# A grouped mixture of experts at the end of a two-block model: the largest group moved to the front, the small pairs set apart, the router's small steps interleaved

**Profile.** How to read it: one execution, slowest core, us unless ns; L and a number is a source line. 1 busy time by engine, 2 the same in 40 slices (tenths; PEclk the granted TensorE clock), 3 DMA queues, 4 the chain that set the end, 5 groups by cost and what they waited for, 6 DMA issues and landing times.

```text
span 1314.9 us, 18142 instructions
## 1 busy us (share of the span) xinstructions
PE 1269.0 (97%) x6642; PEld 1023.7 (78%) x6642; DVE 907.0 (69%) x1475; ACT 674.2 (51%) x919; POOL 167.2 (13%) x320
## 2 busy tenths in 40 slices
PE   8999999999999999999999999999979999999996
PEld 7876788888887877888888888887768888466885
DVE  5989787555566876786555568888679797335556
ACT  6656465444445468455444454584337675233453
POOL 0743110000000446010000000330130000000000
PEclk9999999999999999999999999999989999999998
DMA  8540346666564320436556555455169898897530
GB/s 301 189 160 33 99 152 224 198 191 191 190 172 164 120 97 2 135 122 199 186 189 191 192 154 190 164 189 192 36 279 420 309 375 312 366 382 300 200 129 32
DMA packets 120900, 254.00 MB, mean 193 GB/s; under 512 B 14950, under 2 KB 68348, under 8 KB 108540
## 3 DMA queue, kind: packets, MB, share of 16 engines
q1 hardware_dynamic: 120696, 253.01, 55.4%
q10 hardware_dynamic: 132, 0.03, 0.0%
HBM read 251.97 MB, written 1.05 MB: 192 GB/s over the span
## 4 chain that ended last, share of the span: by engine, by line
PE 80%; DVE 13%; ACT 3%; DMA 2%; issue 2%; ACTq 0%; SPq 0%; DVEq 0%
PE bank L2790 23%; PE bank L2792 22%; PE bank L2791 22%; DVE t_wlo L1714 3%; PE bank L2901 1%; PE bank L3508 1%; PE bank L2924 1%; PE bank L3437 1%; PE bank L2910 1%; PE bank L2935 1%; PE bank L3526 1%; PE bank L2957 1%; DVE t_wlo L1739 1%; PE bank L3031 1%; DMA t_raw<-in_ab_w_in 1%
## 5 line engine op out<-in xcount | busy, mean ns | idle before, releaser
L1714 DVE TENSOR_TENSOR t_wlo<-t_raw,t_whi 128x2048 fp32r<-128x2048 f32 (+2 forms) x137 | 303.0, 2223 | 104.5 <-ACT t_whi L1085 103.6
L2790 PE MATMUL bank<-t_whi,t_bhi 128*128 128x512 f32 (+1 forms) x768 | 300.6, 391 | 5.5 <-DVE t_blo L2059 3.5
L1085 ACT ACTIVATE t_whi<-t_raw 128x2048 fp32r<-128x2048 f32 (+2 forms) x143 | 261.8, 1841 | 75.4 <-PE bank L2792 68.1
L2792 PE MATMUL bank<-t_whi,t_blo 128*128 128x512 f32 (+1 forms) x768 | 293.4, 382 | 0.0
L2791 PE MATMUL bank<-t_wlo,t_bhi 128*128 128x512 f32 (+1 forms) x768 | 293.0, 382 | 0.0
L2790 PE MATMUL bank<-t_whi,t_ahi 128*128 128x512 f32 (+3 forms) x720 | 282.6, 393 | 5.6 <-issue 1.7
L2792 PE MATMUL bank<-t_whi,t_alo 128*128 128x512 f32 (+3 forms) x744 | 286.4, 385 | 0.0
L2791 PE MATMUL bank<-t_wlo,t_ahi 128*128 128x512 f32 (+3 forms) x720 | 276.9, 385 | 0.0
L2790 PEld LDWEIGHTS bank<-t_whi,t_bhi 128*128 128x128 f32 x768 | 144.9, 189 | 38.0 <-issue 5.0
L2792 PEld LDWEIGHTS bank<-t_whi,t_blo 128*128 128x128 f32 x768 | 144.7, 188 | 28.8
L2791 PEld LDWEIGHTS bank<-t_wlo,t_bhi 128*128 128x128 f32 x768 | 145.1, 189 | 25.7
(11 more groups left out here) (473 smaller groups left out, 1492.4 us busy)
## 6 DMA issues: line engine op xcount, KB each, us to landing
t_raw<-in_ffn_w_in SPq DMA_DIRECT2D x88, 512.0 KB, 4.7
t_raw<-in_ffn_w_out SPq DMA_DIRECT2D x22, 1024.0 KB, 4.9
t_raw<-in_w_in SPq DMA_DIRECT2D x18, 1024.0 KB, 5.1
t_raw<-in_exp_w_gate SPq DMA_DIRECT2D x16, 1024.0 KB, 7.9
t_feat<-in_exp_w_down SPq DMA_DIRECT2D x13, 1024.0 KB, 6.7
t_raw<-in_exp_w_down SPq DMA_DIRECT2D x13, 1024.0 KB, 7.1
t_memo<-in_exp_w_up SPq DMA_DIRECT2D x12, 1024.0 KB, 7.9
t_raw<-in_exp_w_up SPq DMA_DIRECT2D x11, 1024.0 KB, 9.1
```

What stands on the lines that cost most here:

```text
L1085: act.activation(whi[slot][:, 0:n], raw[slot][:, 0:n], ACT.Copy).then_inc(hi_done, 1)
L1714: dve.tensor_tensor(wlo[slot][:, 0:n], raw[slot][:, 0:n], whi[slot][:, 0:n].bitcast(F32), ALU.subtract).then_inc(lo_done, 1)
L2790: pe.matmul(dst, lhi, rhi_, start=start, stop=False)
L2792: return pe.matmul(dst, llo, rhi_, start=False, stop=stop)
```

**Timings so far.**

| what | value |
|---|---|
| median of 3 runs | 1317.94 us (1317.86 to 1319.6) |
| the profiled execution | 1316.63 us, of which its span is 1314.9 us |
| mean granted TensorE clock | 0.994 |
| PE, DVE, ACT, POOL busy | 97%, 69%, 51%, 13% |
| DMA engines busy, experts' stretch included | 55% of 16 engines |
| first expert matmul, last expert matmul | 972.88 us, 1302.1 us after the span's start |

**Task.**

```python
g_logits = xt @ rg_w + rg_b;  p_top, g_idx = top_k(softmax(g_logits), 1)      # 1 of 4 groups
e_logits = (xt @ re_w + re_b).reshape(-1, 4, 4)[token, g_idx]                 # its 4 experts
v, e_idx = top_k(e_logits, 2)                                                 # 2 of these 4
comb = softmax(v) * p_top, placed at the experts' columns
for e in range(16):
    y += comb[:, e:e+1] * ((silu(xt @ gate[e]) * (xt @ up[e])) @ down[e])     # 1024 -> 512 -> 1024
```

**Change tried.** The order of groups becomes: sets 0 and 1 are the two slot sets of the largest group, set 2 is still the smallest group, sets 3 and 4 are the second and third largest. The order of runs becomes: three "both" runs, one run for set 0 alone ("first"), pair 0, one single run, pair 1, seven single runs. Weight loads follow that order. `group_rows(0)` and `group_rows(1)` both stand ahead of the first run, then 8 idle matmuls (`idle_up(8)`); a second slot table (`more_slot_ids`) makes the second set of picks without waiting for GpSimd. The largest group's experts are now chosen by VectorE within its chain (`big_chosen`), where steps of two chains alternate so that fewer of them wait; SyncE reads an expert or group number only ahead of the first load that needs it. GpSimd prepares larger tables by single memsets (84 in place of 28) and takes over the last of the four `gained_of` multiplies (1, 1), which VectorE did at line 2739. In the runs, `expert_hidden` of ScalarE stands ahead of the fourth `expert_hi` of the up weights in the runs around the pairs, and ahead of the last `expert_hi` at the very end. Before the change the final run had a scatter of set 4 between its transposes and its down products; now nothing stands there. The core of the diff:

```diff
-PLACE = (1, 2, 3, 0, 0)
+PLACE = (0, 0, 3, 1, 2)
+STEPS = ([("both", k) for k in range(3)] + [("first", 3), ("pair", 0), ("single", 4), ("pair", 1)]
+         + [("single", k) for k in range(5, N_SPLIT)])
+        for t in range(len(STEPS) + 1):        # Experts.__init__: the order of the loads
+            if t < len(STEPS):
+                self.load("up", t)
+            if t:
+                self.load("down", t - 1)
 # SyncE, load_experts
-                groups = [nc.values_load(group_ids[0:1, l:l + 1], ...) for l in range(1, N_GRP)]
+                    if kind == "split" and run < PER_GRP:
+                        w = w[bass.ds(expert_id(run), 1)]
 # GpSimd
+            pool.wait_ge(slab_dve, N["out"][1].done_dve)
+            pool.tensor_tensor(*gained_of(1, 1), ALU.mult).then_inc(flag("moe_prepared"), 1)
 # VectorE, router
             dve.tensor_copy(slot_ids, SCB[0][:, 128:256])
+            dve.tensor_scalar(more_slot_ids, SCB[0][:, 128:256], float(P), None, ALU.add)
-            step(dve.tensor_reduce(twice, by_group, AX, ALU.add))
-            step(dve.scalar_tensor_tensor(out=sort_key, ...))
-            step(dve.tensor_tensor(more, wide(sort_key, 1), wide(sort_key, 2), ALU.is_gt))
-            step(dve.tensor_reduce(place, more, AX, ALU.add))
...
+            dve.tensor_reduce(twice, by_group, AX, ALU.add)
             step(dve.tensor_reduce(least_n, by_group, AX, ALU.min))
+            dve.tensor_tensor(more, wide(twice, 1), wide(twice, 2), ALU.is_gt)
             step(dve.tensor_tensor(least..., ALU.is_equal))
+            dve.tensor_reduce(place, more, AX, ALU.add)
             step(dve.tensor_tensor(USE_OF, HOT12, ...))
+            dve.tensor_tensor(AT, wide(place, 1), wide(index, 2), ALU.is_equal)
             step(dve.tensor_reduce(uses, USE_OF, AX, ALU.add))
+            dve.tensor_tensor(big_least..., AT[:, 0, :]..., ALU.mult)
             step(dve.tensor_tensor(SPLIT[:, :, 0:N_GRP], ghot, ...))
             dve.tensor_tensor(SPLIT[:, :, N_GRP:2 * N_GRP], ...).then_inc(flag("to_count"), 1)
+            step(dve.tensor_tensor(turned_to, turn_to, big_least..., ALU.mult))
+            step(dve.tensor_reduce(big_i, turned_to, AX, ALU.add))
+            dve.tensor_copy(big_experts, big_i).then_inc(flag("big_chosen"), 1)
-            step(dve.tensor_tensor(*gained_of(1, 1), ALU.mult))
             pick_slots(0)
+            pick_slots(1)
 # ScalarE, experts(): step P0 + 1 (single run 4), then P1 and P1 + 1 (run 5)
+                up_hi(4, (2,))
+                expert_hidden(P0)
+                up_hi(4, (3,))
...
+                up_hi(5, (1, 2))
+                expert_hidden(P1)
+                up_hi(5, (3,))
+                expert_tanh(P1 + 1)
+                up_hi(6, range(3))
+                act.wait_ge(direct_used, E.pair_down(1) + 4)
+                group_out(2)
+                expert_hidden(P1 + 1)
+                up_hi(6, (3,))
...
+                    expert_hi(E.down(k - 1))        # steps P1 + 3 to the end
+                    expert_hidden(t - 1)
+                    if t < len(STEPS):
+                        expert_tanh(t)
+                    expert_hi(E.down(k - 1) + 1)
 # TensorE
             rank_tokens()
             group_rows(0)
+            group_rows(1)
+            idle_up(8)
...
+            pair_part(0, 0, TB[0])              # pair 0
+            scatter(1, 0)
+            expert_turn(3)
+            scatter(1, 1)
+            slot_weights(2)
+            pair_part(0, 1, TB[1])
+            group_rows(3)
+            slot_weights(3)
+            expert_down(3)
+            for h in range(2):                  # single run 4
+                up_half(t, gate_bank, 0, h)
+            scatter(0, 0)
+            expert_turn(P0)
+            scatter(0, 1)
+            picks(3)
+            for h in range(2):
+                up_half(t, lambda s: TB[1], 1, h)
+            pair_down(0)
+            pair_part(1, 0, TB[0])              # pair 1
+            expert_turn(P1 - 1)
+            picks(2)
+            pair_part(1, 1, TB[1])
+            expert_down(P1 - 1)
...
+            expert_turn(len(STEPS) - 1)         # the end
+            expert_down(len(STEPS) - 1)
-            expert_turn(N_SINGLE + 5)
-            scatter(4, 0, (G[0], G[1]))
-            pe.wait_ge(picks_out, N_GRP + 1)
-            scatter(4, 1, TB)
-            expert_down(N_SINGLE + 5)
```

More of the change, by code:

```diff
@@ L208, in __init__, with load @@
             self.first_unit.setdefault((kind, what, run), n)
+    def load(self, what, t):
+        kind, n = STEPS[t]
+        self.pair(what, n) if kind == "pair" else self.split(what, n)
     def split(self, what, k):
@@ new lines, in up_hi, with down_hi @@
+            def up_hi(k, parts):
+                for n in parts:
+                    expert_hi(E.up(k) + n)
+            def down_hi(k):
+                for n in range(2):
+                    expert_hi(E.down(k) + n)
+            def experts():
+                group_rows(0, (0,))
+                up_hi(0, (0,))
+                group_rows(0, (1,))
+                group_rows(1, (0,))
+                up_hi(0, (1,))
+                group_rows(1, (1,))
+                up_hi(0, (2,))
+                for g in range(2):
+                    picks(g)
+                up_hi(0, (3,))
+                for g in range(2):
+                    slot_weights(g)
+                for t in range(3):
+                    if t:
+                        for s in range(2):
+                            expert_hidden(t - 1, s)
+                        up_hi(t, (3,))
+                    for s in range(2):
+                        expert_tanh(t, s)
+                    if t:
+                        down_hi(t - 1)
+                    up_hi(t + 1, range(3))
+                for s in range(2):
+                    expert_hidden(2, s)
+                up_hi(3, (3,))
+                expert_tanh(3)
+                down_hi(2)
+                group_rows(2)
+                act.wait_ge(flag("second_set_out"), 1)
@@ L3652, in _ @@
-            for h in range(2):
-                ins = down_half(N_SINGLE + 4, 1, h)
-            ins.then_inc(flag("second_set_out"), 1)
-            for h in range(2):
-                down_half(N_SINGLE + 4, 0, h).then_inc(unit_used, 1)
-            expert_turn(N_SINGLE + 5)
-            scatter(4, 0, (G[0], G[1]))
-            pe.wait_ge(x_half, set_run(N_SINGLE + 5, 0) + 1)
+                if t == P1 + 2:
+                    group_rows(4)
+                    slot_weights(4)
+                pair_down(1) if t == P1 + 1 else expert_down(t - 1)
```

725 lines of the change are left out of this document (312 added, 413 removed).

**Outcome.** New time over old: 1.0043, so close to no change.

The changed kernel takes 1324.04 us (median; 1322.73 to 1328.0) beside 1318.26 us for the kernel before: a ratio of 1.0043, 95% interval 1.0033 to 1.0053. It is 5.8 us slower. In a later set of runs it was 1.0042 (1.0026 to 1.0058). The forecast was 1321.6 us, slower by 3.7; the sign, the range and the places are right, but the size is 2.1 us short, and 1324.04 lies 0.5 us above the span of 1319.5 to 1323.5 that the prediction gave its likeliest case. The profiled execution took 1323.99 us, span 1322.2.

What follows compares the result with a forecast made beforehand. TensorE, busy 97% of the span, was taken as the bound. Losses and +0.15 for the start, less gains of 8.0, gave +3.7 us on 1316.63: 1320.3, or 1321.6 as the median; range 1314.8 to 1326.

Steps and rivals of the forecast that it cites:

- (a): Start: the second gather, moved ahead of the first run, hides behind the first weights' landing and splits; gain 3.6 us.
- rival 4: Start: gathers aren't hidden, run at 1.2 GHz, and the first matmul waits for them; up to 1325 us, chance 0.06.
- (b): Start: two gathers and idle matmuls keep TensorE busy, so the first expert matmuls run at the higher clock; gain 1.4 us.
- (c): Early runs: the wait at 984.84 behind slot_weights(0) on ScalarE goes, gain 1.5 us, and 0.3 for a third wait.
- (d): First pair: the wait at 1132.93 for down weights goes, two scatters and a gather now standing ahead; gain 1.2 us.
- The start: Chain to the first fetch: fewer reads against a longer chain and a port held by GpSimd's multiply; sum +0.15 us.
- (e): Pair 1: landing buffers held by pair 0's down weights restart fetches late; waits of 0.8 and 3.4 us, together 4.2.
- (f): First single run behind pair 1: expert_hidden ahead of the fourth expert_hi on ScalarE makes TensorE wait 2.2 us.
- (g): Run 6: wait 0.8 us for VectorE behind two additions; run 4, with picks besides: 0.5.
- (h): Scatters of sets 0 and 2: only one set's transposes stand between the halves; losses of 1.2 and 0.5 us.
- (i): End: no scatter covers hidden's two parts, wait 1.6 us; the last expert_hi stands behind hidden, 0.6; together 2.2.
- the fall of the clock: Rival: the clock falls in the wait before the down products behind pair 1, costing 1.4 us; 1323.0 us, chance 0.14.

Runs made afterwards that it cites:

- e2: Changed kernel with multiply (1, 1) back on VectorE and the eight idle matmuls left out; ratio to the kernel before 1.0041.
- b3: Changed kernel with ScalarE's and VectorE's splits reordered, last gather in pair 1's wait, set 3's scatter at the end, multiply on VectorE, no idle matmuls: 1315.29 us, ratio 0.9959.
- d1_before_two: Kernel before, plus 12 idle matmuls behind the first gather and slot_weights(0) behind the fourth split on ScalarE; ratio to the kernel before 0.9973.
- a2: Changed kernel with pair 1's eight gate and up fetches bringing only half the columns (result not the model's); ratio to the kernel before 1.0004.
- a1: Changed kernel with ScalarE splitting the fourth up unit around the pairs, and the last down unit, ahead of hidden; ratio to the kernel before 1.0025.
- run 4: Not a follow-up: the expert stage's single run between the pairs, its down products behind pair 1; TensorE waited 0.61 us there in the changed kernel.
- run 6: Not a follow-up: the expert stage's second single run behind pair 1; TensorE waited 0.86 us there in the changed kernel.
- e1: a1 with, on VectorE, the last up unit's remainder ahead of the scatter's second addition for sets 0 and 2; ratio to the kernel before 1.0013.
- c1: Changed kernel with the second half of set 3's scatter moved to between the last transposes and the last down products; ratio to the kernel before 1.0026.
- b2: Changed kernel with the last group's gather moved into the wait before the down products behind pair 1; ratio to the kernel before 1.0017.

**Why the prediction was right, and where it was short.**

(a) Right: 64 matmuls of gathers end 22.7 us after the transposes, while the first weights are ready after 23.8. Without the port's 1.1 us the two meet to 0.1 us (e2, b3), so the cover was just enough, and rival 4 was nearer than the 0.06 I gave it.

(b), (c) Right: of the 1.4 + 1.8 forecast, d1_before_two has all but the third wait's 0.3 on its own: 2.9 forecast, 3.2 us off the stage. Part of the rest is in (b): the low clock before lasted from 972.88 to 976.1, and half of that is 1.6.

(d) Right as far as the trace shows it: no wait stands before the down products behind the first pair. No run isolates it.

The start: +0.15 forecast, +0.19 and +0.16 in two profiles, but two errors cancel. I had the idle matmuls hidden; they end 0.6 us after the first weights are ready. And these were ready 0.45 us earlier after the transposes than the first matmul had come before, not 0.15 later. The Trainium skill ("SBUF — State Buffer", Who interferes with whom) says that the engine that starts first keeps the port for its whole instruction. Here GpSimd's multiply ran from 949.56 to 951.62 and a step of 128 x 2 numbers from 950.38 to 951.64, 1.26 us for 0.16: the trace agrees.

(e) Right in mechanism (a2 and the chain), and nearly in size: 4.2 forecast, 4.7 and 4.0 us in two profiles of the same kernel.

(f) 2.2 forecast, 2.07 found, ScalarE's order as said (a1).

(g) The sizes, 0.5 and 0.8, were met by 0.61 and 0.86 us. The step named ScalarE's order in run 4 and VectorE's additions in run 6; the runs show VectorE's in both (a1 left them, e1 took them away), so for run 4 the place and size came out right for another reason than the one given. The wait of 0.38 us at 1284.17 is the same thing once more, with the scatter of set 3 (c1), and is not in the sum: I had worked out only the runs around the pairs and the end.

(h) All three scatters have 1.0 us between their halves: +1.5 in the list of waits (3.0 for 1.5), +1.7 forecast.

(i) 1.6 + 0.6 forecast, 1.41 + 0.35 found; c1 and a1 show both causes.

What was short is the step "Rivals", not one of the letters. I set the fall of the clock behind the wait of (e) against the forecast, at 0.14, as a case of its own that would cost 1.4 us. It is neither apart nor certain: it comes on top of (e), cost 1.6 us, and came in four executions of six, about 1.1 us on the mean. That belongs in the sum, and with it the forecast would have been 1322.7. The Trainium skill ("TensorE: Matmul & The Clock Gate", HAM oscillation) describes a loop in which every wait for data, of some 3 to 5 us there, sends the array to half rate; here a wait of 3.0 to 3.1 us did so in four executions of six, and the measurement decides.

Of the 2.1 us by which the sum was short, this is 1.1 and the wait of (g) at 1284.17 another 0.4. The last 0.6 no run settles, and it hides more: by their brackets (f), (h) and (i) came out 0.8 us under their terms together, (e) and (g) only 0.3 over on the mean of two profiles. What rows show is that a bracket understates what a wait costs. Around 1284.17, from 1282.95 to 1284.94, six matmuls took 1.99 us where the six before them, from 1281.59 on, took 1.36, so the wait of 0.38 us cost 0.63. An estimate from that: 0.25 us more for each of the six waits by which the twelve exceed those of before, 1.5 us in all, the size of what is missing.

A slip that changes nothing: added up from the cases, the prediction's chances are 0.18 for faster and 0.49 for slower, not 0.19 and 0.48.

**What to carry to other kernels.**

A reordering by size moves every small thing that the old order happened to cover: the second half of a scatter, the split that stood ahead of a dependent step, the work between transposes and the products that need them. For each queue write down what stands ahead of the split that the bottleneck wants next, and put first what depends only on weights; that alone took 3.8 us off here (e1, by the ratios). And where a wait for fetches can't be avoided, place in it work that has its inputs already: a gather of 32 products vanished in a wait of 3.1 us (b2). And before a reordering is credited with its gains, try them on the old order: two small edits there brought 3 of the 8 us at none of the costs (d1).

**What the runs showed of the hardware.**

A wait of 3.0 us for weights was followed by the lower clock in four executions of six and by nothing in two, with the same products on either side and waits of the same length to 0.1 us. Once the fall came during the products ahead of the wait (e2), and once, the long wait being filled, behind one of 2.06 us (b2) that in the seven other profiles which have it was followed by the clock at 1.00. So one profile of a stage with such waits is uncertain by 1.6 us, more than most single edits here are worth; the stage's length with the clock beside it, or some ten timed runs, tells more than one span.
